# Reordering eight waits of a decoder layer on eight cores: weight casts, one chunk's recurrence, and a projection's banks

### What does this kernel compute?

```python
...
    for l in range(DEPTH):
        h = rmsnorm(x, norm_mix_pre[l])
        y = hybrid_mixer(h, w_in[l], ...)
        x = x + rmsnorm(y, norm_mix_post[l])
        h = rmsnorm(x, norm_xa_pre[l])
        y = memory_cross_attention(h, rmsnorm(mem, norm_mem[l]), xa_w_q[l], xa_w_kv[l], xa_w_o[l])
        x = x + rmsnorm(y, norm_xa_post[l])
        h = rmsnorm(x, norm_ffn_pre[l])
        y = conv_gated_ffn(h, ffn_w_up[l], ffn_conv_w[l], ffn_conv_b[l], ffn_w_down[l])
        x = x + rmsnorm(y, norm_ffn_post[l])
...
    log_a = -LRU_C * r * jax.nn.softplus(-lam.astype(jnp.float32))
    a = jnp.exp(log_a)
    u = jnp.sqrt(-jnp.expm1(2.0 * log_a)) * (i * xf)
...
```

### Which lines change?

Eight places are changed. (1) GpSimd scales its half of a chunk before it sends the queries' halves across. (2) The taps of the chunk before last move from slots 7 and 8 of step NC-2 to 5 and 7, the gates stay; the last chunk's decay, root and sweep move out of the last slots to behind them, and the second last sweep goes one slot forward. (3) The first memory unit's `lo` is written right behind the memory's own rests. (4) The root of the second norm, its inversion and its sums of squares come before a weight cast, and in the middle of a unit pair on TensorE. (5) The wait for the last value rests stands one product later. (6) In cross attention the order on the three engines is changed, and the separate `W.lo(dve, BACK + 2)` is gone, so that this unit's rest is written with the one behind it. (7) The back projection goes over four PSUM banks, and its third product starts before `apply(3)`. (8) The first two units of the up projection are cast and their rests written in the last rounds of the back projection.

```diff
                 R_.lo(pool, len(RESIDENTS), nc.gpsimd)
+                N1.scale(pool, nc.gpsimd, 1, 0)
                 pool.wait_ge(q_rest, QUERY)
...
                     pool.dma_start(both[0:HD, :, 1], both[HD:P, :, 1]).then_inc(q_out, 16)
-                N1.scale(pool, nc.gpsimd, 1, 0)
 
...
         CONVOLVED = [(c + 1, s) for c in range(NC - 2) for s in (1, 2)] + [(NC - 2, 7), (NC - 2, 8), (NC - 1, 3), (NC - 1, 4)]
-        DECAYED = [(c + 1, 6) for c in range(NC - 2)] + [(NC - 1, 2), (NC - 1, 7)]
-        ROOTED = [(c + 1, 7) for c in range(NC - 2)] + [(NC - 1, 3), (NC - 1, 8)]
-        SWEPT = [(c + 2, 1) for c in range(NC - 3)] + [(NC - 2, 8), (NC - 1, 4), (NC, 1)]
+        TAPPED = CONVOLVED[:-2 * LT] + [(NC - 2, 5), (NC - 2, 7)] + CONVOLVED[-LT:]
+        DECAYED = [(c + 1, 6) for c in range(NC - 2)] + [(NC - 1, 2), (NC, 0)]
+        ROOTED = [(c + 1, 7) for c in range(NC - 2)] + [(NC - 1, 3), (NC, 1)]
+        SWEPT = [(c + 2, 1) for c in range(NC - 3)] + [(NC - 2, 8), (NC - 1, 3), (NC, 2)]
 
...
             return divmod(CONVOLVED.index(at), LT) if at in CONVOLVED else None
+
+        def convolved(g):
+
+            return divmod(TAPPED.index(slots[g]), LT) if slots[g] in TAPPED else None
 
...
                 for g in range(len(slots)):
-                    p = recur(g, 0)
+                    p = convolved(g)
                     if p and p[0]:
...
                         nc.scalar.activation(leave[0:n, g % 2, 0:q, 0:CH], z, ACT.Sigmoid, scale=-SCALE).then_inc(left_out, 1)
-                    if chunk_at(DECAYED, g) is not None:
+                    if it < NC and chunk_at(DECAYED, g) is not None:
                         decaying(chunk_at(DECAYED, g))
...
                         N.root(act, passing_bank(("a", c, 0)), c - 2)
-                    if chunk_at(ROOTED, g) is not None:
+                    if it < NC and chunk_at(ROOTED, g) is not None:
                         rooting(chunk_at(ROOTED, g))
...
                             round_keys(nc, B, tile, bank).then_inc(part_hi, 1)
-                    p = recur(g, 0)
+                    p = convolved(g)
                     if p:
...
                     if g == VALUES:
+                        decaying(NC - 1)
                         W.hi(act, KU + 3)
+                    if it == NC and s == 1:
+                        rooting(NC - 1)
                 W.hi(act, KU + 4)
...
 
+                def bracket(c):
+                    dve.wait_ge(squares, c + 1)
+                    nc.vector.scalar_tensor_tensor(out=th[:, :, 0:width(c)], in0=sqr[:, :, 0:width(c)], scalar=1.0,
+                                                   in1=th[:, :, 0:width(c)], op0=ALU.add, op1=ALU.mult).then_inc(prod, 1)
+
                 for g in range(len(slots)):
...
                                                            in1=f32(hi[:, k]), op0=ALU.mult, op1=ALU.subtract).then_inc(h_lo, 1)
+                        if c == NC:
+                            W.lo(dve, 1)
                     if (it, s) == (0, 2):
...
                             .then_inc(scanned, 1)
-                    c = chunk_at(DECAYED, g)
-                    if c is not None:
-                        dve.wait_ge(squares, c + 1)
-                        nc.vector.scalar_tensor_tensor(out=th[:, :, 0:width(c)], in0=sqr[:, :, 0:width(c)], scalar=1.0,
-                                                       in1=th[:, :, 0:width(c)], op0=ALU.add, op1=ALU.mult).then_inc(prod, 1)
+                    if it < NC and chunk_at(DECAYED, g) is not None:
+                        bracket(chunk_at(DECAYED, g))
                     p = part(g)
...
                         N.scale(dve, nc.vector, 0, NC - 2)
-                    p = recur(g, 0)
+                    p = convolved(g)
                     if p:
...
                         nc.vector.tensor_tensor(acc_halo[:, :], acc_halo[:, :], own_head[:, 0:SBW], ALU.mult).then_inc(headed, 1)
+                        bracket(NC - 1)
                 W.lo(dve, KU + 4)
...
                 H.cast(act, 0, PAIRS)
+                NM.root(act, slice(1, 2))
                 W.hi(act, KU + 8)
-                NM.root(act, slice(1, 2))
                 values(2)
...
                 exponent(3)
+                read(2)
                 table(ACT.Sqrt)
-                read(2)
                 p_cast(3)
...
                     W.hi(act, BACK + n + 3)
+                    F.hi(act, n - KD + 3)
                     act.wait_ge(W.used, BACK + n + 1)
-                    J2.square(PS[:, n % 2, 0:T], n)
+                    J2.square(PS[:, n % 4, 0:T], n)
                 J2.root(act)
...
                 H.on_vector(dve, 0, PAIRS)
+                NM.invert(dve, slice(1, 2))
                 W.lo(dve, KU + 8)
-                NM.invert(dve, slice(1, 2))
                 values(2)
...
                 read(1)
+                p_rest(2)
+                peaks(3)
                 J1.invert(dve)
-                peaks(3)
-                W.lo(dve, BACK + 2)
-                p_rest(2)
                 normalize(3)
+                read(2)
                 W.lo(dve, BACK + 3)
-                read(2)
                 p_rest(3)
...
                     W.lo(dve, BACK + n + 3)
-                    J2.evict(dve, PS[:, n % 2, 0:T], n)
+                    F.lo(dve, n - KD + 3)
+                    J2.evict(dve, PS[:, n % 4, 0:T], n)
                 J2.on_vector(dve, F, 3)
...
                 values(1, lambda: NM.average(pe, slice(0, 1)))
-                values(2)
-                NM.average(pe, slice(1, 2))
+                values(2, lambda: NM.average(pe, slice(1, 2)))
                 values(3)
...
                     last.then_inc(W.used, 1)
-                    if n == 0:
+                    if n == 1:
                         pe.wait_ge(kv_lo, KU + MT * VG)
...
                             pe.wait_ge(q_lo, KD - 1 + n)
+                        elif n < 4:
+                            pe.wait_ge(raised, TN * XH)
                         else:
-                            J2.freed(pe, n - 1)
+                            J2.freed(pe, n - 3)
                     wh, wl = early[n]
...
                     for k in range(k0, k1):
-                        last = products(nc, PS[:, n % 2, 0:T], wh[:, k], wl[:, k], oh[:, k], ol[:, k], k == 0, k == KD - 1)
+                        last = products(nc, PS[:, n % 4, 0:T], wh[:, k], wl[:, k], oh[:, k], ol[:, k], k == 0, k == KD - 1)
                     if k1 == KD:
...
                 score(3)
+                apply(2)
                 out(0, 0, 4)
-                apply(2)
                 out(1, 0, 4)
...
                 out(1, 4, 6)
+                out(2, 0, 6)
                 apply(3)
...
                 out(1, 6, 8)
+                out(2, 6, 8)
                 for n in range(2, KD):
-                    out(n, 0, KD)
+                    if n > 2:
+                        out(n, 0, KD)
                     if n == 2:
...
                     J2.average(pe, n - 1)
```

### What does the profiler show before the change?

One profiled execution on the slowest core, in us unless ns is written; L12 is line 12 of the kernel. 1 busy time (PEld: TensorE's weight loads), 2 busy tenths in 40 slices (PEclk: granted clock), 3 DMA queues, 4 the chain that ended last, 5 costly groups with the idle time before them and its releaser, 6 DMA issues. The chain is left out here.

```text
span 853.4 us, 17911 instructions; the slowest of 8 cores (852.0 to 853.4 us)
## 1 busy us (share of the span) xinstructions
PE 774.7 (91%) x5678; PEld 727.6 (85%) x5678; DVE 571.4 (67%) x952; ACT 489.3 (57%) x904; POOL 336.6 (39%) x393
## 2 busy tenths in 40 slices
PE   4998899999999999999888798898859999999993
PEld 4997798889889897988777698797849899999993
DVE  5649367778877878788868676666545755666332
ACT  5684264757657584847676554555445666666330
POOL 0167352645445262726233100010204788887002
PEclk9999799999999999999999999899988999999997
DMA  8764201002010101011132275422444455576401
GB/s 252 223 150 98 76 1 50 2 13 65 1 50 2 51 1 51 2 50 32 45 100 90 86 202 171 123 77 74 127 146 148 158 190 191 180 222 222 150 2 50
DMA packets 33290, 83.67 MB, mean 98 GB/s; under 512 B 3488, under 2 KB 16928, under 8 KB 33200
## 3 DMA queue, kind: packets, MB, share of 16 engines
q1 hardware_dynamic: 32112, 81.47, 31.2%
q0 software_dynamic: 1088, 1.06, 0.7%
HBM read 79.36 MB, written 2.11 MB: 95 GB/s over the span
## 5 line engine op out<-in xcount | busy, mean ns | idle before, releaser
L171 PE MATMUL PS<-blk_h_hi,all_res_whi 128*128 128x258 f32 x480 | 141.4, 295 | 18.0 <-DVE all_res_wlo L150 10.3
L173 PE MATMUL PS<-blk_h_hi,all_res_wlo 128*128 128x258 f32 x480 | 138.7, 289 | 0.0
L172 PE MATMUL PS<-blk_h_lo,all_res_whi 128*128 128x258 f32 x480 | 138.7, 289 | 0.0
L1236 DVE TENSOR_TENSOR_SCAN sb_stick<-sb_leave,sb_start 128x514 f32<-128x514 f32 (+1 forms) x71 | 93.0, 1310 | 28.3 <-ACT sb_leave L1143 24.3
L171 PEld LDWEIGHTS PS<-blk_h_hi,all_res_whi 128*128 128x128 f32 x480 | 94.3, 196 | 20.7 <-issue 20.6
L172 PEld LDWEIGHTS PS<-blk_h_lo,all_res_whi 128*128 128x128 f32 x480 | 94.7, 197 | 0.2
L1047 POOL COPY sb_left<-sb_stick 128x2 f32<-128x2 f32 (+1 forms) x71 | 13.1, 184 | 206.9 <-DVE sb_stick L1236 206.9
L173 PEld LDWEIGHTS PS<-blk_h_hi,all_res_wlo 128*128 128x128 f32 x480 | 94.3, 197 | 0.0
L143 ACT ACTIVATE all_res_whi<-all_res_raw 128x1024 fp32r<-128x1024 f32 (+1 forms) x64 | 69.4, 1086 | 30.2 <-PE PS L173 29.7
L171 PE MATMUL PS<-all_h_h,all_res_kw_hi 128*128 128x256 f32 x256 | 74.7, 292 | 1.9 <-ACT sb_u L1093 1.2
L173 PE MATMUL PS<-all_h_h,all_res_kw_lo 128*128 128x256 f32 x256 | 72.4, 283 | 0.0
(11 more groups left out here) (334 smaller groups left out, 2593.9 us busy)
## 6 DMA issues: line engine op xcount, KB each, us to landing
all_res_raw_ffn<-w_up SPq DMA_DIRECT2D x26, 512.0 KB, 4.4
all_res_raw<-w_up SPq DMA_DIRECT2D x18, 512.0 KB, 4.4
all_res_raw<-w_kv SPq DMA_DIRECT2D x16, 512.0 KB, 4.3
all_x_x<-xT SPq DMA_DIRECT2D x7, 1024.0 KB, 7.4
all_res_raw_ffn<-w_down SPq DMA_DIRECT2D x10, 704.0 KB, 5.3
all_res_raw<-w_down SPq DMA_DIRECT2D x6, 704.0 KB, 5.6
all_res_raw<-w_out SPq DMA_DIRECT2D x8, 512.0 KB, 4.3
all_res_raw<-w_q SPq DMA_DIRECT2D x8, 512.0 KB, 3.8
```

The costliest lines, as they stand in the source:

```text
L171: nc.tensor.matmul(out, wh, xh, start=start, stop=False)
L172: nc.tensor.matmul(out, wh, xl, start=False, stop=False)
L173: return nc.tensor.matmul(out, wl, xh, start=False, stop=stop)
L1236: nc.vector.tensor_tensor_scan(flat(stick[:, g % 2]), flat(leave[:, g % 2]), flat(start), 1.0, ALU.mult, ALU.add)\
```

### How long did it take before?

| what | value |
|---|---|
| time, median of 3 runs | 859.76 us (858.43 to 861.46) |
| span of the profiled execution, slowest core | 853.4 us |
| TensorE busy (matmul) | 774.7 us, 91% |
| VectorE, ScalarE, GpSimd busy | 67%, 57%, 39% |
| mean granted TensorE clock | 0.966 |
| TensorE busy in 410 to 430, 430 to 450, 450 to 470, 470 to 490 us | 14.12, 19.30, 16.66, 15.69 of 20 us |
| TensorE busy and granted clock in 620 to 650 us | 20.23 of 30 us, 0.77 |
| join 1: its root starts; TensorE ends the three products behind it | 544.63 us; 561.13 us |
| join 2: its root starts; TensorE ends the three products behind it | 630.25 us; 651.00 us |

### What was expected?

TensorE, busy 91% of the span with matmuls unchanged, bounds the kernel, so its waits are summed: 4.5 (join 2) + 6 (last chunk) + 1 (norm, value rests) - 1 (cross attention) = 10.5 us, giving 849 us, range 843.5 to 855.

### Did it help?

Change in run time: +0.38%.

| | kernel before | changed kernel |
|---|---|---|
| time, median of 18 runs each | 858.94 us | 861.89 us |
| ratio of the times | | 1.0038, 95% interval 1.0024 to 1.0052 |
| span of the profiled execution, slowest core | 853.4 us | 858.2 us |
| TensorE busy (matmul) | 774.7 us | 785.6 us |
| mean granted clock, cores | 0.966 to 0.970 | 0.950 to 0.956 |

The change makes the kernel slower by 0.38%. So the spans lie 4.8 us apart and the medians 3.0.

What follows compares the result with a forecast made beforehand.

Steps and rivals of the forecast that it cites:

- Join 2: TensorE's wait for the first up units' rests: with two of three units made before, 4.5 us saved.
- The range of join 1: Join 1, whose units are ready, as measure for join 2: 16.5 us from root to three products' end, against 20.75.
- The last chunk of attention: Waits of 3.1 us each for a memory unit's rest and a difference go, gates' idle time shortens: 6 us saved.
- the second norm with the later wait for value rests: The second norm's new order and the later wait for value rests: about 1 us saved together.
- Cross attention: Second back unit's rest comes at about 601 us instead of 596.08; the earlier third product repays most: 1 us lost.
- The strongest way to the other side: Late rest holds up the projection 4 us or more, last chunk's end as much again: about 864 us; slower 0.04.

Runs made afterwards that it cites:

- the kernel with the cross attention alone: The kernel before with only the new cross attention order, the four banks and the early third product (parts 6 and 7); 898.3 us against 895.1, ratio 1.0043.

### Why was the prediction wrong?

The forecast was 849 us, 10 us faster; the kernel became 0.38% slower (861.89 against 858.94 us, interval 0.24 to 0.52%), outside the range. The main cause is one weight unit's rest in cross attention. The change drops its own call, and VectorE writes it with the next unit's, 5 us after the peaks. TensorE stands 4.2 us for it and then, on most cores, runs the larger part of 10 us at half clock. The stage from the first transposes of cross attention to the end of the back projection takes 61.9 us instead of 55.5. With that one line put back it takes 54.9, and the whole kernel is 7.7 and 6.4 us faster (872.0 to 864.3 and 872.1 to 865.7 us, each pair on one chip). That is the largest cause shown, and not the only one.

Point by point. TensorE's granted clock also falls to 0.81 for stretches while it is busy; the stage times here are medians of eight cores that had no such stretch.

- *Join 2 would save 4.5 us, since two of three up units are cast before it.* Right: 20.8 to 16.4 us. The range of join 1, 16.5 us, was the right measure.
- *The last chunk of attention would save 6 us and the second norm with the later wait for value rests 1 us.* Near: 4.8 us up to the end of attention, 1.7 behind it. The waits for the first memory unit and for a difference (3.1 us each) are gone. The decay, the root and their table loads now stand behind the last sigmoid.
- *Cross attention would lose 1 us, because the third product, started earlier, repays the late rest.* This is the step that failed. That the second product and the last transposes would wait for the late rest was seen, but the rest of the new order repaid only 0.6 us (54.9 with the line back, 55.5 before). The term was sized at 1 us and measured 6.4, which is 5.4 of the 13 us between forecast and outcome. Most of it is the wait: on two cores whose clock recovered early the stage took 59.3 us, still 4.4 more than with the line back. The other 2.6 us are the longer stay at the low clock behind the wait on most cores: in the windows of 590 to 610 us TensorE did 85 matmuls at 0.78 and 0.71, where the kernel with the line back did 133 at 1.00. The strongest way to the other side named the held up projection with 4 us or more, but the chances left only 0.04 to slower.
- *Nothing else had a term in the sum.* Two stages moved by 1.5 us each. GpSimd now scales its half chunk (3.4 us) before it sends the queries' halves, and attention starts only when they have arrived: 96.5 against 94.9 us. With the halves sent first again it started at 93.4 and 94.1 us. And in the feed-forward a wait of 1.8 us for GpSimd, the same in both kernels, is now followed by the low clock, 0.72 in 668 to 674 us where it was 1.00: 191.2 against 189.7 us. With the two up units cast early and nothing else changed, the feed-forward takes the same 191.2 us.
- *What remains.* The traced cores without a stretch at 0.81 give 850.5 against 852.5 us, but the eight of the changed kernel differ by up to 9 us among themselves. Over all runs on one chip, such cores (told by a mean clock of 0.955 or more) take 851.8 us in the changed kernel (36 cores), 851.6 in the kernel before (112) and 844.7 with the line back (40). So there the gains and losses cancel, and the line alone is worth 7 us. The measured time is that of the slowest core, and there the changed kernel lost 3 us in the first measurement and 6 us on this chip (ratio 1.0069, 1.0032 to 1.0105). Those are cores with stretches at 0.81. No term of the sum held this. In the first traces all eight cores of the changed kernel have them (855.4 to 858.2 us) and the kernel before has none, but that execution took 854.9 us where its timed runs took 858.9, so its usual runs may have them too.
- *Open.* Whether the change draws such stretches to itself, moves them or only met them isn't shown, and on some chips they outweigh all else. On a second chip the changed kernel took 872.0 us beside 892.5 for the kernel before (865.8 to 897.6 in seven runs), and on a third the kernel with the line back took 0.967 of the time of the kernel before (0.961 to 0.973). An estimate: with the line back, the 861.89 us would be 854 to 855.5 us by the 6.4 and 7.7 us of the two pairs, and the change a gain of 3 to 5 us in the first measurement. Measured beside the kernel before on the chip with the 36 and 112 cores, it was 865.7 against 866.5 us, no difference beyond the interval.

### What carries over to other kernels?

When a write is moved behind other work, ask when its reader comes, and price the wait by the clock that follows it as well: here 4.2 us of waiting cost 6.4 to 7.7 in the whole kernel, some 4.4 as the wait and 2.6 as the clock in the stage. A line that is dropped "because the next call does both" moves the first of the two to the place of the second. In a kernel on all cores compare single cores at equal granted clock, many of them and on one chip, before a difference of half a per cent is given to the program: eight traced cores each said 2 us faster here, and 36 against 112 said no difference.

### What did the runs show of the hardware?

TensorE's granted clock has a third value beside 0.5 and 1.00 here: 0.81, while it is busy 46 to 50 of 50 us, on pairs of cores at once, in stretches of a few to some 160 us. It costs less than the 19% of the clock. In the feed-forward, without a pause, TensorE does 123 matmuls in 16 us at 0.82 and 520 in 62 us at 1.00, which is 8% fewer in a microsecond. Some 160 us of it made the feed-forward 15 us longer (202.9 against 188.1 us from the end of its third product to its last one, in the kernel with the cross attention alone and the kernel before). In the first half of attention 161 us of it made attention and the output projection 17.6 us longer (461.8 against 444.2 us on two cores of the changed kernel). Some 145 us between 480 and 650 us, where TensorE waits more, cost 6 to 11 us of the span.

The same wait of 1.8 us in the feed-forward was followed by full clock in one kernel and by 0.72 in the other, with the same busy time in the six windows around it (33.97 and 33.98 of 36 us). One of the six, in the kernel before and then in the changed one (busy us and number of instructions for PE, PEld, DVE, ACT, POOL; granted clock, DMA share, GB/s):

```profile
668.00:674.00 6.00, 4.22 (x35) 4.25 (x36) 4.07 (x12) 3.88 (x8) 5.59 (x3) 1.00 0.31 94
...
668.00:674.00 6.00, 5.57 (x34) 5.60 (x35) 2.77 (x8) 2.40 (x4) 4.95 (x3) 0.72 0.55 175
```

And the same wait of 4.2 us in cross attention was followed by a short stay at the low clock on two cores of one trace (0.83, then 1.00 in the windows 590 to 610 us) and by a long one on the others (0.87, then 0.62 on core 2), worth 2.6 us of the stage.
